# Keeping the first FFN's gated features in fp32 and splitting them item by item

### What is the reference?

```python
for i in range(DEPTH):                       # DEPTH = 2
    h = rms_norm(x, mixer_norm_w[i])
    if i % 2 == 0:
        x = x + forgetting_attention(h, attn_w_in[0], attn_b_f[0], attn_w_out[0])
    else:
        x = x + spatial_gating_mixer(h, sgu_w_in[0], ..., sgu_w_out[0])
    g, u = jnp.split(rms_norm(x, ffn_norm_w[i]) @ ffn_w_in[i], 2, axis=-1)
    x = x + (jax.nn.silu(g) * u) @ ffn_w_out[i]
return rms_norm(x, final_norm_w)
```

### Which lines change?

The gated features stay in `aT` in fp32, one copy each (half the size). Just before their output item they are split into `aP`, which has two slots, each for the features of one item; slot `i % 2` is written again when item `i - 2` of the output has been used. The room gained makes `inputs1` a buffer that lasts to the end (the nineteenth), and `inputs0` takes items up to 28. The load order becomes the plain one. The own rows `x1` lie where `q_tok` did, and their load moves from ScalarE's queue (head 14 of the attention) to SyncE's, ahead of item 25. Several small tiles move. The warm-up products at the start go from 14 to 9.

```diff
@@ -65,7 +65,7 @@
 
 SCRATCH = 512
 
-WARM = 14
+WARM = 9
 
 PIECES = 4
 PIECED = [0, 1, N_ITEMS - 2, N_ITEMS - 1]
@@ -116,16 +116,16 @@
 HI_SLOT = {n: high_slot(n) for n in range(WHOLE) if n not in PLAIN and n not in HALVED}
 HI_AFTER = {n: max([m for m in HI_SLOT if m < n and HI_SLOT[m] == HI_SLOT[n]], default=-1) for n in HI_SLOT}
 for _n in (FIRST["ao"] + 2, FIRST["ao"] + 3, FIRST["in0"], FIRST["in0"] + 1):
-    HI_AFTER[_n] = FIRST["ao"] - 1
+    HI_AFTER[_n] = FIRST["ao"] - 1 if high_slot(_n) != 1 else FIRST["ao"] + 1
 
 
 
 
 ROOM = {"high1": (5, N_ITEMS), "high2": (6, N_ITEMS), "high3": (FIRST["k"] - 1, N_ITEMS), "own": (FIRST["k"] - 1, N_ITEMS),
-        "queries": (9.5, N_ITEMS), "values0": (9.7, N_ITEMS), "inputs0": (FIRST["ao"] - 1, 23),
-        "inputs1": (FIRST["ao"] - 1, 31), "late": (FIRST["ao"] - 0.7, N_ITEMS)}
-
-LOADS = [*range(23), *range(24, 29), 23, *range(29, N_ITEMS)]
+        "queries": (9.5, N_ITEMS), "values0": (9.7, N_ITEMS), "inputs0": (FIRST["ao"] - 1, 29),
+        "inputs1": (FIRST["ao"] - 1, N_ITEMS), "late": (FIRST["ao"] - 0.7, N_ITEMS)}
+
+LOADS = [*range(N_ITEMS)]
 
 
 def plan_loads():
@@ -204,7 +204,7 @@
         room_at["own"] = top[0] - 8 * KD * P
         wt = place("wt", [P, KD, P])
         q_tok = at("q_tok", [P, D], F32, top[0] - 4 * D)
-        oN = at("oN", [P, PAIRS // 2, P], F32, top[0] - 4 * D)
+        x1 = at("x1", [P, D], F32, top[0] - 4 * D)
         ident = place("ident", [P, P])
         ones = place("ones", [P, P])
         both = place("both", [P, 2, OWN])
@@ -232,6 +232,7 @@
         x_in = at("x_in", [P, KD, T], F32, top[0] - 4 * TT * D)
 
         qz = place("qz", [P, PAIRS, 2, 2, P], F32R)
+        oN = at("oN", [P, PAIRS // 2, P], F32, top[0] - 4 * ITEM)
         sq = at("sq", [P, KD, T], F32, top[0] - 4 * KD * T)
         work = top[0]
         k_tmp = place("k_tmp", [P, T])
@@ -254,24 +255,24 @@
 
 
         top[0] = base
-        aT = place("aT", [P, KF, 2, P], F32R)
+        aT = place("aT", [P, KF, P])
         aT2 = at("aT2", [P, KF, OWN], F32, base)
-
-        shift_rows = at("shift_rows", [G + 1, P], F32, base)
-
-        assert ROOM["inputs0"][1] == FIRST["in0"] + 7 and ROOM["inputs1"][1] < FIRST["in0"] + 2 * CHUNKS
-        room_at["inputs0"] = base + 3 * (KF // CHUNKS) * 8 * P
+        last_w = at("last_w", [P, BLK], F32, base + 4 * KF * OWN)
+
+
+        v = at("v", [P, GW], F32, base)
+        sum_rows = at("sum_rows", [G + 1, G * OWN], F32, base + 4 * GW)
+        shift_rows = at("shift_rows", [G + 1, P], F32, base + 4 * GW + 4 * G * OWN)
+        x2 = at("x2", [P, BLK], F32, base + 4 * GW)
+        last_in = at("last_in", [2, BLK + P], F32, base + 4 * GW + 4 * BLK)
+        assert 4 * KF * OWN + 4 * BLK <= 4 * GW
+
+
+        assert ROOM["inputs0"][1] == FIRST["in0"] + 13
+        room_at["inputs0"] = base + 6 * (KF // CHUNKS) * 4 * P
         room_at["inputs1"] = room_at["inputs0"] + 4 * ITEM
-        assert room_at["inputs1"] + 4 * ITEM <= top[0]
-
-
-        v = at("v", [P, GW], F32, room_at["inputs1"])
-        assert base + 4 * KF * OWN <= room_at["inputs0"]
-        sum_rows = at("sum_rows", [G + 1, G * OWN], F32, room_at["inputs0"])
-        x2 = at("x2", [P, BLK], F32, room_at["inputs0"])
-        last_in = at("last_in", [2, BLK + P], F32, room_at["inputs0"] + 4 * BLK)
-        last_w = at("last_w", [P, BLK], F32, room_at["inputs0"] + 8 * BLK + 4 * P)
-        wsT = at("wsT", [P, G, OWN], F32, room_at["inputs0"] + 4 * G * OWN)
+        assert room_at["inputs1"] >= max(top[0], base + 4 * GW + 4 * G * OWN + 4 * P)
+        top[0] = room_at["inputs1"] + 4 * ITEM
         high2 = place("high2", [P, ITEM], F32R)
         xT = place("xT", [P, KD, OWN])
         assert top[0] <= values_at
@@ -283,7 +284,6 @@
         top[0] += 4 * ITEM
         high1 = place("high1", [P, ITEM], F32R)
         assert top[0] == work
-        x1 = place("x1", [P, D])
         high3 = at("high3", [P, ITEM], F32R, top[0])
         high = [wh[:, 0, :], high1[:, :], high2[:, :], high3[:, :]]
         y_fin = at("y_fin", [P, BLK], F32, top[0])
@@ -299,6 +299,8 @@
         stats = place("stats", [P, 4, 6])
         lncol = place("lncol", [P, 2])
         rstd = place("rstd", [P, 1])
+        wsT = at("wsT", [P, G, OWN], F32, top[0])
+        aP = place("aP", [P, 2, 2, 2, P], F32R)
         ends.append(top[0])
         assert max(ends) <= nc.sbuf_usable_end, (ends, nc.sbuf_usable_end)
 
@@ -344,8 +346,8 @@
         half_out = sem("half_out")
         x1_done, x1_sq, x1_turned = sem("x1_done"), sem("x1_sq"), sem("x1_turned")
         hh_done, hl_done, xT_copied = sem("hh_done"), sem("hl_done"), sem("xT_copied")
-        silu_done, a_done, a_turned, ah_done, al_done = (sem(n) for n in ("silu_done", "a_done", "a_turned", "ah_done",
-                                                                          "al_done"))
+        silu_done, a_done, a_turned, a_copied = (sem(n) for n in ("silu_done", "a_done", "a_turned", "a_copied"))
+        ah_done, al_done = sem("ah_done"), sem("al_done")
         vg_done, stats_done, vc_done, mix_scaled = (sem(n) for n in (
             "vg_done", "stats_done", "vc_done", "mix_scaled"))
         tiles_marked, rstd_ready, vc_pool = sem("tiles_marked"), sem("rstd_ready"), sem("vc_pool")
@@ -466,6 +468,11 @@
                     sp.dma_start(bf[:, :], b_forget).then_inc(bf_loaded, 16)
                 elif n == 5:
                     sp.dma_start(mask[:, :], causal).then_inc(mask_loaded, 16)
+                elif n == 25:
+
+                    sp.wait_ge(q_turned, 2)
+                    sp.wait_ge(xt_loaded, 16)
+                    sp.dma_start(x1[:, :], x_tok).then_inc(xt_loaded, 16)
                 item(n)
             sp.wait_ge(y_ready, 1)
             sp.dma_start(y_out[:, 0:HALFB], y_fin[:, 0:HALFB]).then_inc(stored, 16)
@@ -673,10 +680,6 @@
             for h in range(H):
                 if h % 2 == 1 and h < H - 1:
                     keys_high((h + 1) // 2, (0,))
-                if h == H - 2:
-
-                    act.wait_ge(kl_done, H)
-                    act.dma_start(x1[:, :], x_tok).then_inc(xt_loaded, 16)
                 act.wait_ge(s_shifted, h + 1)
 
                 ge(act, e_turned, h - 1)
@@ -717,10 +720,17 @@
             tokens_squared(0)
             hi(19)
 
-            def hidden_high(j):
+            def hidden(j):
                 act.wait_ge(a_turned, j + 1)
-                nc.scalar.activation(aT[:, 2 * j:2 * j + 2, 0, :], quad(bank[j % 2])[:, 0:2, :], ACT.Copy)\
-                    .then_inc(ah_done, 1)
+                nc.scalar.activation(aT[:, 2 * j:2 * j + 2, :], quad(bank[j % 2])[:, 0:2, :], ACT.Copy)\
+                    .then_inc(a_copied, 1)
+
+            def hidden_high(i):
+
+                act.wait_ge(a_copied, i + 1)
+                if i >= 2:
+                    act.wait_ge(items_used, FIRST["out0"] + i - 1)
+                nc.scalar.activation(aP[:, i % 2, :, 0, :], aT[:, 2 * i:2 * i + 2, :], ACT.Copy).then_inc(ah_done, 1)
 
             for j in range(CHUNKS):
                 n = FIRST["in0"] + 2 * j
@@ -728,7 +738,7 @@
                     act.wait_ge(r_done, 2)
                 else:
                     hi(n + 4)
-                    hidden_high(j - 1)
+                    hidden(j - 1)
                 act.wait_ge(items_used, n + 2)
 
                 ge(act, a_done, j - 1)
@@ -737,10 +747,14 @@
                 if j == 0:
                     hi(n + 4)
                 hi(n + 5)
+            hidden_high(0)
+            hidden_high(1)
             for i in range(CHUNKS - 1):
+                if i < CHUNKS - 2:
+                    if i == CHUNKS - 3:
+                        hidden(CHUNKS - 1)
+                    hidden_high(i + 2)
                 hi(FIRST["out0"] + i + 4)
-                if i == 0:
-                    hidden_high(CHUNKS - 1)
 
 
             features_high(1, N_SGU)
@@ -1086,16 +1100,15 @@
             scale_from(2, 1, r_col[:, 0:1])
             lo(19)
 
-            def hidden_low(j):
-                dve.wait_ge(ah_done, j + 1)
-                nc.vector.tensor_tensor(aT[:, 2 * j:2 * j + 2, 1, :], quad(bank[j % 2])[:, 0:2, :],
-                                        aT[:, 2 * j:2 * j + 2, 0, :].bitcast(F32), ALU.subtract).then_inc(al_done, 1)
+            def hidden_low(i):
+                dve.wait_ge(ah_done, i + 1)
+                nc.vector.tensor_tensor(aP[:, i % 2, :, 1, :], aT[:, 2 * i:2 * i + 2, :],
+                                        aP[:, i % 2, :, 0, :].bitcast(F32), ALU.subtract).then_inc(al_done, 1)
 
             for j in range(CHUNKS):
                 n = FIRST["in0"] + 2 * j
                 if j >= 1:
                     lo(n + 4)
-                    hidden_low(j - 1)
                 dve.wait_ge(silu_done, j + 1)
 
                 ge(dve, a_turned, j - 1)
@@ -1105,10 +1118,11 @@
                 if j == 0:
                     lo(n + 4)
                 lo(n + 5)
+            hidden_low(0)
+            hidden_low(1)
```

(8 more changed lines are left out.)

### What does the profiler show before the change?

The page is one execution under the profiler, slowest core; times in us unless marked ns, Lnnn a source line. Parts: engine busy times, 40 slices in busy tenths (PEclk is TensorE's granted clock), DMA queues, the critical chain, the costliest instruction groups (busy, mean ns, idle before and its releaser), DMA issues.

```text
span 409.2 us, 4980 instructions; the slowest of 8 cores (406.2 to 409.2 us)
## 1 busy us (share of the span) xinstructions
PE 395.3 (97%) x1954; PEld 279.9 (68%) x1954; DVE 227.4 (56%) x293; ACT 210.2 (51%) x268; POOL 30.7 (8%) x38
## 2 busy tenths in 40 slices
PE   8999999999999999999999999999999999999675
PEld 8868888887888866778888888777453633335442
DVE  2867827576666666799999888779620010000001
ACT  5942607556555568698877777688212022113001
POOL 1000200131000000000000000012523100000000
PEclk9888888888888888899999999999999999999998
DMA  8999977994322359999898999999999999999991
GB/s 209 333 335 343 317 242 255 302 332 139 104 102 82 124 146 310 345 326 341 298 318 289 326 315 360 339 342 327 342 342 335 323 350 340 349 337 338 348 310 55
DMA packets 19807, 116.34 MB, mean 284 GB/s; under 512 B 2612, under 2 KB 3013, under 8 KB 6728
## 3 DMA queue, kind: packets, MB, share of 16 engines
q1 hardware_dynamic: 18896, 114.76, 84.1%
q10 hardware_dynamic: 888, 1.26, 1.0%
HBM read 115.75 MB, written 0.26 MB: 283 GB/s over the span
## 4 chain that ended last, share of the span: by engine, by line
PE 81%; DMA 8%; DVE 6%; ACT 3%; issue 1%; ACTq 1%; POOL 0%; DVEq 0%; POOLq 0%
PE bank L1216 16%; PE bank L1218 16%; PE bank L1217 16%; PE bank L1508 11%; DMA raw_late<-w_out 8%; PE bank L1529 5%; PE bank L1244 3%; PE bank L1403 2%; PE bank L1351 2%; PE bank L1360 2%; PE bank L1229 2%; DVE wl_high L870 1%; DVE wl L870 1%; ACT high L565 1%; PE bank L1583 1%
## 5 line engine op out<-in xcount | busy, mean ns | idle before, releaser
L870 DVE TENSOR_TENSOR wl<-raw,high 128x2048 fp32r<-128x2048 f32 x17 | 38.8, 2288 | 5.7 <-ACT high L565 5.7
L1218 PE MATMUL bank<-high,hT 128*128 128x512 f32 x92 | 36.6, 397 | 0.0
L1217 PE MATMUL bank<-high,hT 128*128 128x512 f32 x92 | 36.2, 393 | 0.0
L565 ACT ACTIVATE high<-raw 128x2048 fp32r<-128x2048 f32 x17 | 32.6, 1917 | 3.6 <-PE bank L1218 3.6
L870 DVE TENSOR_TENSOR wl<-raw,wh 128x2048 fp32r<-128x2048 f32 x14 | 31.9, 2288 | 4.2 <-ACT wh L565 4.1
L565 ACT ACTIVATE wh<-raw 128x2048 fp32r<-128x2048 f32 x14 | 26.8, 1913 | 5.7 <-DMA raw<-w_v 2.9
L1508 PE MATMUL bank<-raw,h_own 128*64 128x512 f32 x128 | 29.5, 598 | 0.0
L1216 PE MATMUL bank<-xl,kh 128*128 128x512 f32 x64 | 29.0, 453 | 0.0
L1216 PE MATMUL bank<-wl,hT 128*128 128x512 f32 x68 | 27.7, 407 | 0.6 <-DVE wl L870 0.6
L1217 PE MATMUL bank<-xh,kh 128*128 128x512 f32 x64 | 27.7, 433 | 0.0
L1218 PE MATMUL bank<-xh,wl 128*128 128x512 f32 x64 | 27.7, 433 | 0.0
(11 more groups left out here) (280 smaller groups left out, 835.1 us busy)
## 6 DMA issues: line engine op xcount, KB each, us to landing
raw<-w_in SPq DMA_DIRECT2D x25, 1024.0 KB, 15.4
raw<-w_out SPq DMA_DIRECT2D x11, 1024.0 KB, 9.1
raw_high<-w_in SPq DMA_DIRECT2D x9, 1024.0 KB, 14.7
raw<-w_so SPq DMA_DIRECT2D x6, 1024.0 KB, 15.3
raw<-w_sv SPq DMA_DIRECT2D x5, 1024.0 KB, 8.5
raw<-w_pieces SPq DMA_DIRECT2D x16, 256.0 KB, 11.7
raw<-w_q SPq DMA_DIRECT2D x4, 1024.0 KB, 21.1
raw<-w_k SPq DMA_DIRECT2D x4, 1024.0 KB, 27.9
```

The costliest lines, as they stand in the source:

```text
L565: nc.scalar.activation(hi_of(n), raw_of(n), ACT.Copy).then_inc(w_hi, 1)
L870: nc.vector.tensor_tensor(lo_of(n), raw_of(n), hi_of(n).bitcast(F32), ALU.subtract).then_inc(w_lo, 1)
L1217: nc.tensor.matmul(out_, a[0], b[0], start=False, stop=False)
L1218: return nc.tensor.matmul(out_, a[1], b[0], start=False, stop=stop)
```

### What were the times without the change?

| | before |
|---|---|
| time, median of 2 runs | 410.53 us (410.21 to 410.84) |
| profiled execution: time, and span of its slowest core | 411.4 us, 409.2 us |
| TensorE busy | 395.3 us (97%) |
| VectorE busy | 227.4 us (56%) |
| ScalarE busy | 210.2 us (51%) |
| GpSimd busy | 30.7 us (8%) |
| read from HBM by one core | 115.75 MB |
| last of the chain of work: TensorE, loads | 81%, 8% of the span |

### Did it help?

New time over old: 1.0567, so slower.

The changed kernel takes 434.46 us (median of 11 runs, 433.47 to 436.51), the kernel before 410.99 us (median of 10, 410.21 to 412.66). The ratio is 1.0567, with a 95% interval of 1.0544 to 1.0589: the change costs some 23 us.

The account below looks back on a forecast made before the run. The end was taken as set by loads running without pause from 290 us and by late last weights. TensorE's 5.5 us delay minus 6.05 us of tail waits gave about -0.5 us, so 410.0 us, range 407.6 to 413.0.

Parts of the forecast that it names:

- The gaps in the loads of the first FFN would go: First FFN load stream: one more lasting buffer should mostly remove gaps of about 1.3 and 2.0 us, 3.3 in all.
- TensorE would wait about 5.5 us for the split features: Before the first FFN's first output product: start moves from 234.37 to about 239.95 us, behind both halves of a weight item.
- The queued loads would hardly break: Around the first output product: loads queued about 8.5 us deep, so with the added buffer the stream should hardly break.
- the first gain: Load side: closing the first FFN gaps would alone end the loads, and the kernel, some 3 us earlier.
- TensorE's waits for weights near the end would take the pause up, -0.5 us in sum: Tail, 380 to 400 us: 6.05 us of waits take up TensorE's 5.5 us delay; sum about -0.5 us.
- that the pause would cost its own length and nothing behind it: From the first output product to the tail: TensorE simply runs 5.5 us late, with no further cost in the sum.
- the unlikely side: Strongest way to the other side: pause lowers TensorE's clock or breaks loads by 2 to 3 us, about 412.5 us.
- The fewer warm-up products, priced at nothing: Start of the kernel: fewer warm-up products were taken to change the time by nothing.

Follow-up runs that it names:

- the stop of 2.64 us: Kernel before plus one wait for the high part of weight item 41 ahead of the first output product: 411.18 us against 411.29 on the third chip.

### Why was the prediction wrong?

The forecast was 410.0 us, no change; 434.46 us were measured.

**The cause.** The change makes TensorE stand still for 5.30 us before the first output product of the first FFN. About 11 us after the end of that pause its granted clock falls to 0.81 of full speed and stays there for some 160 us (from about 251 to 411 us on the slowest core), in which it was 1.00 before. One wait of 4.96 us put into the kernel before, with nothing of the change, gave 434.15 us; filling the pause of the changed kernel with products that nobody reads gave 411.07 us, and splitting the features one weight item earlier, which leaves 1.74 us of pause, 407.86 us, both without the late fall.

**The gaps in the loads of the first FFN would go: right.** In the stretches from 190 to 200 and from 210 to 220 us the shares of the loads went from 0.87 and 0.80 to 1.00 and 1.01.

**TensorE would wait about 5.5 us for the split features: right.** It waited 5.30 us, behind the two halves of weight item 41 as forecast.

**The queued loads would hardly break: too hopeful.** In the stretch from 240 to 250 us the share fell to 0.56 in the changed kernel. With the pause filled with products, and so at a clock of 1.00, it fell to 0.77: 2.3 us were lost there, which gave part of the first gain back.

**TensorE's waits for weights near the end would take the pause up, -0.5 us in sum: right in the main, but only at an unchanged clock.** With the pause filled, the first output product came 4.8 us later than in the kernel before, the waits from 380 to 400 us went from 6.05 to 2.29 us, so by 3.8, and the kernel took 411.07 us against 410.82 for the kernel before on that chip. The sum holds within 1 us for a TensorE that is late but hardly stops.

**The step that failed: that the pause would cost its own length and nothing behind it.** A lower clock was thought of, at 2 to 3 us together with broken loads, and left to the unlikely side. A short slow return was there, 12 products 0.43 us apart in place of 0.23, and cost 2.3 us. What was missed came behind it: 160 us at 0.81 that cost about 20 us, with products of own positions 22% longer (8.56 us for 32 records in place of 7.02). A sign of it was in the trace of before: all its cores had run at 0.81 from about 14 to 174 us under full load; the forecast counted nothing for a second such stretch. Nothing in that trace showed that a pause could bring one, as the longest wait of TensorE on its slowest core after 180 us was 1.33 us.

**Two levels, two readings.** The Trainium skill, in "TensorE: Matmul & The Clock Gate", section "What's actually happening", says that the array's clock falls to 1.2 GHz when it idles and comes back to 2.4 GHz with work. By that rule the 12 products behind the pause are the only slow ones, and the loss at the lower clock is their 2.3 us; the trace agrees on these products and shows far more behind them. The same page, in the section "Seeing it yourself", tells of a peak-current limiter that takes the whole die to 13/16 of the clock and holds it while the load lasts. The level agrees with the 0.81 of this trace; the rest does not: cores 2 and 3 had 1.00 while cores 0 and 1 of their die had 0.81 (20 to 160 us), in the kernel before the clock rose to 1.00 between 170 and 180 us, and in the changed kernel again at 411 us, both with TensorE busy all the time. The measurement decides here.

**The fewer warm-up products, priced at nothing: right for the slowest core.** With 14 in place of 9 the changed kernel took 433.83 us (2 runs), against 434.46.

### What carries over to other kernels?

When operands are prepared just in time, put the first preparation ahead of the work that its consumer does not need yet: two short splits behind a 4 us weight split stopped TensorE for 5.30 us, and one item earlier they stopped it for 1.74 us. In a kernel on all cores price a new stop of TensorE not by its length but by the clock behind it: look at the granted clock of the stretches before and after, and ask how much work follows. Here a stop of 5 us cost 23 us on one chip; on another it did so in some executions and not in others, so look at the cores one by one. If a stop can't be removed, put products into an unused bank in its place: they took only time that was a wait already, and the kernel came back to 411.07 us.

### What did the runs show of the hardware?

- A stop of 1.74 us brought no slow products and no fall in the profiles read. One of 2.64 us brought, on 7 of 8 cores in one profile and on 5 of 8 in another, about 3 us of products at the 1.2 GHz level (0.43 us apart for 512 columns) and then 1.00 again. Stops of 4.96 and 5.30 us brought such a slow return on every core profiled and on most of them 0.81, which began 8 to 13 us after the end of the stop on the cores looked at (5 and 2 of the changed kernel, 0 and 5 with the 4.96 us stop alone). It was not settled where between 2.64 and 4.96 us the risk begins, or how much of it is the chip's, as the stop of 2.64 us did not run on the chip on which nearly all cores fell.
- Where its start and end were read in a profile, the level of 0.81 lasted about 160 us: from about 14 to 174 us in the kernel before, and in the changed kernel from 251 to 411 us on core 5 and from 238 to 399 us on core 2. It ended with TensorE busy. It can last longer: in one execution of the kernel before, with no added stop, four cores had mean clocks of 0.812 to 0.817 over the whole kernel (437.41 us).
- That level came and stayed by pairs of cores: in one execution of the changed kernel cores 0, 1, 4 and 5 had it in the first stretch and cores 2, 3, 6 and 7 had not. A kernel's time is that of the slowest core, so one pair is enough to set it.
- Chips differ: the same kernel before took 410.8 to 411.3 us on two chips and 399.73 us on another, where its clock was near 1.00 throughout in 17 of 19 executions. The kernel before with the stop of 4.96 us had the late fall in at least 15 of 16 pairs on one chip and in three to seven of 16 on another, as far as mean clocks and spans tell.
